# Grouped attention's projections and output as three products of split operands

### Which function is being tuned?

```python
def gqa_qkv(h, prm, pos):
    B, L, _ = h.shape
    p = h @ prm['w_in']                       # 1024 x 1536
    q, k, v = jnp.split(p, [1024, 1280], axis=-1)
    q = rmsnorm_2(q.reshape(B, L, 16, 64), prm['g_q'])
    k = rmsnorm_2(k.reshape(B, L, 4, 64), prm['g_k'])
    v = v.reshape(B, L, 4, 64)
    if pos is not None:
        q, k = axial_rope(q, *pos), axial_rope(k, *pos)
    return q, k, v
...
out_l = latent_attention(q_l, k_l, v_l, k_c, v_c, 0.125).reshape(B, S, 1024) @ prm['w_out']
xl = xl + ga1_l * out_l
```

### Which lines change?

Every product with `gqa_w_in_2` and `gqa_w_out_2` takes split operands. H of this layer is split in Pre (hh, hl), the 20 weight chunks are split as they pass (4 split buffers), and the attention's output is taken out of PSUM twice: ScalarE writes its rounded copy, VectorE, waiting for that copy, the remainder. Scores, exponentials and weighted values are as before.

```diff
@@ Pre.dve (Pre.act likewise)
-            chunks.begin_dve(e, 0, 1)
+            chunks.begin_dve(e, begun, 1)
...
@@ Onto.dve (and Onto.act with parts.act)
+            if self.parts is not None:
+                self.parts.after(e, self.parts.dve, (self.S.name, self.key, f))
             self.one_dve(e, f)
@@ Rows.pe
-                ins = e.matmul(got[tb][:, 0:self.width], self.lhs(k, tb), w[0], k == 0, k == K - 1)
+                out, x = got[tb][:, 0:self.width], self.lhs(k, tb)
+                if len(w) == 2:
+                    e.matmul(out, x[0], w[0], k == 0, False)
+                    e.matmul(out, x[1], w[0], False, False)
+                    ins = e.matmul(out, x[0], w[1], False, k == K - 1)
...
@@ Attention.act, at the end of a round
+            if pair is not None and len(self.pairs[pair][4]) == 2:
+                e.wait_ge(*S.pe.at(("o", pair)))
+                e.activation(self.pairs[pair][4][0], g.banks.of((name, "o", pair))[:, 0:256], ACT.Copy).then_inc(*a.up(("oh", pair)))
@@ Attention.dve, at the end of a round
                 e.wait_ge(*S.pe.at(("o", pair)))
-                e.tensor_copy(self.pairs[pair][4], g.banks.of((name, "o", pair))[:, 0:256]).then_inc(*v.up(("o", pair)))
+                out = self.pairs[pair][4]
+                if len(out) == 2:
+                    e.wait_ge(*S.act.at(("oh", pair)))
+                    e.tensor_tensor(out[1], g.banks.of((name, "o", pair))[:, 0:256], out[0].bitcast(F32), SUB).then_inc(*v.up(("o", pair)))
@@ Heads.act (Heads.dve likewise, ahead of scaled_dve)
             self.taken_act(e, i)
+            self.parts.after(e, self.parts.act, (self.S.name, "item", i))
@@ Gqa.__init__
-        O = self.O = g.sb(st, "gqo", [P, 8, 256])
+        OH = self.OH = g.sb(st, "gqoh", [P, 8, 256], F32R)
+        OL = self.OL = g.sb(st, "gqol", [P, 8, 256], F32R)
+        self.parts = Parts(g, st, S, "gq", 4, 0)
+            hh = g.sb(s1, "gqhh", [P, KT, T], F32R)
+            hl = g.sb(s1, "gqhl", [P, KT, T], F32R)
+            pre.parts = (hh, hl)
@@ Gqa.led_pe
-            ins = e.matmul(self.lead[f], w[0], self.O[:, k, :], k == 0, k == KT - 1)
+            ins = pe_tile(e, self.lead[f], w, (self.OH[:, k, :], self.OL[:, k, :]), k == 0, k == KT - 1)
@@ Gqa.act (Gqa.dve likewise)
-        self.pre.act(e, needs)
+        self.parts.begin_act(e, 0, 2)
+        self.pre.act(e, needs, self.parts, 2)
         self.g.root_table(e)
         self.heads.act(e)
+        self.parts.after(e, self.parts.act, (S.name, "v"))
```

More of the change, by code:

```diff
@@ L829, in pe, with act @@
             self.sums.total_pe(e)
-    def act(self, e, needs, chunks=None):
+    def act(self, e, needs, chunks=None, begun=0):
         g, a, key, c0, c1 = self.g, self.S.act, self.key, self.c0, self.c1
@@ L837, in act @@
         if chunks is not None:
-            chunks.begin_act(e, 0, 1)
+            chunks.begin_act(e, begun, 1)
         if not self.summed:
@@ L841, in act @@
         if chunks is not None:
-            chunks.begin_act(e, 1, 2)
+            chunks.begin_act(e, max(begun, 1), 2)
         for tok in self.ada.ready(self.jshift) + self.ada.ready(self.jscale):
@@ L870, in low, with dve @@
                         SUB).then_inc(*v.up((self.key, "lo", k)))
-    def dve(self, e, needs, chunks=None):
+    def dve(self, e, needs, chunks=None, begun=0):
         g, v, key, c0, c1 = self.g, self.S.dve, self.key, self.c0, self.c1
@@ L881, in dve @@
             self.scaled(e, 0, g.AC)
-            chunks.begin_dve(e, 0, 1)
+            chunks.begin_dve(e, begun, 1)
             self.scaled(e, 1, g.AC)
             self.low(e, 0)
-            chunks.begin_dve(e, 1, 2)
+            chunks.begin_dve(e, max(begun, 1), 2)
         for k in range(0 if chunks is None else 2, KT):
@@ L953, in __init__ @@
         self.specs, self.rhs, self.j, self.sums = specs, rhs, j, sums
-        self.N = c1 - c0
+        self.N, self.parts = c1 - c0, None
     def ready(self):
@@ L1002, in act @@
         for k in range(KT):
+            if self.parts is not None:
+                self.parts.after(e, self.parts.act, (self.S.name, self.key, k))
             self.sums.square_act(e, k, self.g.X[:, k, self.c0:self.c1], [self.S.dve.at((self.key, "x", k))])
@@ L1442, in pe @@
             for tb in range(self.blocks):
-                ins = e.matmul(got[tb][:, 0:self.width], self.lhs(k, tb), w[0], k == 0, k == K - 1)
+                out, x = got[tb][:, 0:self.width], self.lhs(k, tb)
[3 more added lines that the diff above has]
+                    ins = e.matmul(out, x[0], w[1], False, k == K - 1)
+                else:
+                    ins = e.matmul(out, x, w[0], k == 0, k == K - 1)
         ins.then_inc(*p.up(self.key))
@@ L1638, in dve @@
                 e.wait_ge(*S.pe.at(("o", pair)))
-                e.tensor_copy(self.pairs[pair][4], g.banks.of((name, "o", pair))[:, 0:256]).then_inc(*v.up(("o", pair)))
+                out = self.pairs[pair][4]
+                if len(out) == 2:
+                    e.wait_ge(*S.act.at(("oh", pair)))
+                    e.tensor_tensor(out[1], g.banks.of((name, "o", pair))[:, 0:256], out[0].bitcast(F32), SUB).then_inc(*v.up(("o", pair)))
+                else:
+                    e.tensor_copy(out[0], g.banks.of((name, "o", pair))[:, 0:256]).then_inc(*v.up(("o", pair)))
                 g.banks.done((name, "o", pair), v.now())
@@ L2016, in __init__ @@
             pairs.append(([self.Q4[q, h, :] for q in half], [self.KK[q, :] for q in half], T,
-                          [[self.VV[:, tb, q] for tb in range(4)] for q in half], self.OA[:, h, :],
+                          [[self.VV[:, tb, q] for tb in range(4)] for q in half], [self.OA[:, h, :]],
                           [self.FAR[:, 0:256], self.FAR[:, 256:512]], [g.V("sink", h), g.V("sink", h + 4)]))
@@ L2222, in __init__ @@
                               [[self.MV[:, tb, 64 * h:64 * h + 64] for tb in range(nk // P)] for h in two],
-                              OM[:, i // 2, c0:c0 + 256], None, None))
+                              [OM[:, i // 2, c0:c0 + 256]], None, None))
         self.SA = Step(g, "mlaa")
@@ L3172, with __init__ @@
     SLOTS = 4
-    def __init__(self, g, st, S, items):
-        self.g, self.S, self.items, self.n = g, S, items, len(items)
+    def __init__(self, g, st, S, items, parts):
+        self.g, self.S, self.items, self.n, self.parts = g, S, items, len(items), parts
         self.m = g.sb(st, "hdm", [P, self.SLOTS, T])
@@ L3261, in dve @@
             if i < self.n:
+                self.parts.after(e, self.parts.dve, (self.S.name, "item", i))
                 self.scaled_dve(e, i)
@@ L3303, in __init__ @@
         heads = lambda f: [(64 * (8 * (f // 4) + f % 4 + 4 * s), 64 * (8 * (f // 4) + f % 4 + 4 * s) + 64) for s in range(2)]
-        items = [([W(wi, k, 1024 + f * P, ix) for k in range(KT)], lambda k: g.H[:, k, :], K[:, f, :], g.V("gg_k"),
+        self.parts = Parts(g, st, S, "gq", 4, 0)
+        both = lambda k, c0, c1: (hh[:, k, c0:c1], hl[:, k, c0:c1])
+        items = [([W(wi, k, 1024 + f * P, ix) for k in range(KT)], lambda k: both(k, 0, T), K[:, f, :], g.V("gg_k"),
                   slice(256, 512)) for f in range(2)]
-        items += [([(wi, ix, (k * P, k * P + P), heads(f), P, P) for k in range(KT)], lambda k: g.H[:, k, 256:512], Q[:, f, :],
+        items += [([(wi, ix, (k * P, k * P + P), heads(f), P, P) for k in range(KT)], lambda k: both(k, 256, T), Q[:, f, :],
                    g.V("gg_q"), slice(0, 256)) for f in range(8)]
-        self.heads = Heads(g, st, S, items)
-        self.v = Rows(g, S, "v", 4, [W(wi, k, 1280, ix, 256) for k in range(KT)], lambda k, tb: g.H[:, k, tb * P:tb * P + P],
+        self.heads = Heads(g, st, S, items, self.parts)
+        with ExitStack() as s1:
+            hh = g.sb(s1, "gqhh", [P, KT, T], F32R)
+            hl = g.sb(s1, "gqhl", [P, KT, T], F32R)
+            pre.parts = (hh, hl)
+        self.v = Rows(g, S, "v", 4, [W(wi, k, 1280, ix, 256) for k in range(KT)], lambda k, tb: both(k, tb * P, tb * P + P),
                       VV, 256)
@@ L3314, in __init__ @@
             pairs.append(([Q[q, f, :] for q in half], [K[q, f // 4, :] for q in half], T,
-                          [[VV[:, tb, kv + 64 * s:kv + 64 * s + 64] for tb in range(4)] for s in range(2)], O[:, f, :], None, None))
+                          [[VV[:, tb, kv + 64 * s:kv + 64 * s + 64] for tb in range(4)] for s in range(2)],
+                          [OH[:, f, :], OL[:, f, :]], None, None))
         self.SA = Step(g, "gqaa")
@@ L3319, in __init__ @@
                         lambda f: [("gqa_w_out_2", ix, heads(k), (f * P, f * P + P), P, P) for k in range(KT)],
-                        lambda k: O[:, k, :], 17, after)
+                        lambda k: (OH[:, k, :], OL[:, k, :]), 17, after)
+        self.out.parts = self.parts
     def turned(self, pair):
@@ L3350, in pe @@
         self.pre.pe(e)
+        g.ws.begin(self.parts)
         self.heads.pe(e, self.pre.each)
@@ L3357, in pe @@
```

(5 more changed lines are left out.)

### What does the profiler show before the change?

One profiled execution on the slowest core, in us unless ns is written; L12 is line 12 of the kernel. 1 busy time (PEld: TensorE's weight loads), 2 busy tenths in 40 slices (PEclk: granted clock), 3 DMA queues, 4 the chain that ended last, 5 costly groups with the idle time before them and its releaser, 6 DMA issues.

```text
span 2527.9 us, 38834 instructions
## 1 busy us (share of the span) xinstructions
PE 2342.7 (93%) x15014; PEld 1745.8 (69%) x15014; DVE 1760.0 (70%) x3412; ACT 1053.4 (42%) x2068; POOL 338.9 (13%) x534
## 2 busy tenths in 40 slices
PE   7999999799999899989999999999899998998996
PEld 3788887565788799944454577775677775667775
DVE  4875787667756687734758677775688875747895
ACT  4222212224232434423144244442477773446884
POOL 0111110010001011000200233330112210001210
PEclk9999999899999999989998999999899999998998
DMA  8566654242225478711110000000389982126995
GB/s 305 193 207 198 218 191 158 105 142 92 100 67 195 153 245 292 251 55 61 42 43 34 26 3 2 3 2 29 119 295 342 338 299 101 51 84 207 338 335 193
DMA packets 114919, 386.47 MB, mean 153 GB/s; under 512 B 20144, under 2 KB 22320, under 8 KB 114480
## 3 DMA queue, kind: packets, MB, share of 16 engines
q1 hardware_dynamic: 76496, 275.81, 31.3%
q0 software_dynamic: 34848, 95.47, 11.2%
q10 hardware_dynamic: 3392, 12.72, 1.3%
HBM read 389.16 MB, written 26.21 MB: 164 GB/s over the span
## 4 chain that ended last, share of the span: by engine, by line
PE 40%; DVE 11%; DMA 9%; ACT 4%; issue 3%; POOL 1%; DVEq 0%; ACTq 0%; SPq 0%; POOLq 0%
PE ps L144 38%; DMA RG<-in_w 7%; PE ps L147 2%; DVE moe0wl L153 2%; DVE moe1wl L153 2%; DMA AR<-in_a 1%; ACT moe0wh L150 1%; DVE H L161 1%; DVE f2wl L153 1%; ACT moe1wh L150 1%; DVE acc L161 0%; DMA moe0back<-moe_outs 0%; DVE X L161 0%; POOL rwWU L153 0%; DVE moe1xl L153 0%
## 5 line engine op out<-in xcount | busy, mean ns | idle before, releaser
L144 PE MATMUL ps<-H,RG 128*128 128x256 f32 (+2 forms) x1088 | 357.5, 489 | 14.0 <-ACT H L150 14.0
L161 DVE SCALAR_TENSOR_TENSOR acc<-AR,cs,acc 128x512 f32<-128x512 f32 x420 | 295.5, 746 | 45.7 <-DMA AR<-in_a 43.4
L144 PEld LDWEIGHTS ps<-H,RG 128*128 128x128 f32 (+1 forms) x1088 | 205.0, 193 | 149.1 <-issue 132.3
L153 DVE TENSOR_TENSOR moe0wl<-RG,moe0wh 128x1024 fp32r<-128x1024 f32 x144 | 173.4, 1219 | 42.3 <-ACT moe0wh L150 38.9
L150 ACT ACTIVATE moe0wh<-RG 128x1024 fp32r<-128x1024 f32 x144 | 150.9, 1060 | 73.3 <-DMA RG<-in_w 45.1
L200 POOL DMA_DIRECT2D AR<-in_a x152 | 82.1, 540 | 697.1 <-DVE acc L161 509.3
L150 ACT ACTIVATE f1wh<-RG 128x1024 fp32r<-128x1024 f32 x66 | 69.7, 1061 | 230.3 <-PE ps L144 230.2
L153 DVE TENSOR_TENSOR moe1wl<-RG,moe1wh 128x1024 fp32r<-128x1024 f32 x120 | 144.1, 1219 | 25.2 <-ACT moe1wh L150 17.6
L144 PE MATMUL ps<-f1hh,f1wh 128*128 128x512 f32 x352 | 142.4, 405 | 4.6 <-DVE f1hl L153 4.6
L150 ACT ACTIVATE moe1wh<-RG 128x1024 fp32r<-128x1024 f32 x120 | 125.9, 1062 | 49.7 <-DMA RG<-in_w 30.1
L144 PE MATMUL ps<-f1hl,f1wh 128*128 128x512 f32 x352 | 140.7, 400 | 0.0
(11 more groups left out here) (633 smaller groups left out, 5776.3 us busy)
## 6 DMA issues: line engine op xcount, KB each, us to landing
RG<-in_w SPq DMA_DIRECT2D x524, 512.0 KB
AR<-in_a POOLq DMA_DIRECT2D x152, 512.0 KB, 3.8
moe0back<-moe_outs ACTq DMA_DIRECT2D x4, 1024.0 KB, 8.0
CT<-in_consts ACTq DMA_DIRECT2D x1, 2562.0 KB, 14.1
X<-in_x ACTq DMA_DIRECT2D x1, 2048.0 KB, 11.6
moe_rows<-moe0ht POOLq DMA_DIRECT2D x4, 512.0 KB, 5.0
moe1back<-moe_outs ACTq DMA_DIRECT2D x2, 1024.0 KB, 5.9
X<-in_ctx ACTq DMA_DIRECT2D x1, 1024.0 KB, 5.9
```

Of the source, the lines that this page charges most:

```text
L144: return Silent() if self.e is None else self.e.matmul(out, lhs, rhs, start=start, stop=stop, skip_group_check=True)
L153: return Silent() if self.e is None else self.e.tensor_tensor(out, a, b, op)
L161: return Silent() if self.e is None else self.e.scalar_tensor_tensor(out=out, in0=a, scalar=s, in1=b, op0=op0, op1=op1)
```

### How long did it take before?

| | us |
|---|---|
| median of 3 runs (2519.02 to 2533.42) | 2531.17 |
| span of the profiled execution | 2527.9 |
| TensorE busy, whole span | 2342.7 |
| VectorE busy, whole span | 1760.0 |
| ScalarE busy, whole span | 1053.4 |
| grouped attention, from its first product with w_in (2110.7) to its last with w_out (2266.2) | 155.5 |
| split of one chunk elsewhere: ScalarE's copy (moe1wh), mean of one | 1.041 |
| split of one chunk elsewhere: VectorE's remainder (moe1wl), mean of one | 1.217 |

### What was predicted before the run?

TensorE was taken to bound the projections, with VectorE becoming the limit in the head stage after the change. Attention +15, projections +1, output -4 and earlier weights -1 gave +11, or 2542; predicted 2541 us, between 2522 and 2556.

### Did it help?

Change in run time: +0.38%.

The changed kernel takes 2539.99 us (median of 20 runs) against 2528.53 us for the kernel before in the same session; the ratio is 1.0038, 95% interval 1.0021 to 1.0055, so it is some 10 us slower (0.0038 of 2528.53 is 9.6; the two medians lie 11.5 apart).

The account below looks back on a forecast made before the run.

Parts of the forecast that it names:

- the wait in the evicting rounds: Attention: VectorE waits for ScalarE's rounded copy behind exponentials and transposed copies, losing some 2.4 us in each of six rounds.
- three fp32r products are cheaper than one f32 product: Projections, 256 columns: three fp32r cost 0.36 us against 0.43; over 192 units TensorE sheds about 14.5 us.
- VectorE's remainder of 1.22 us per chunk: Head stage: added to VectorE's about 3.0 us per query item it makes 4.25, just today's 4.3.
- +1 was forecast: Projections: attention begins when it did, 2 us either way; entered in the sum as +1 us.
- VectorE is the limit of the whole head stage: Head stage: with the splits of H and the first chunks ahead, VectorE becomes the limit there.
- Attention was forecast at +15: Attention: 14 us lost over six evicting rounds and 1 more for the last two pairs.
- 6 x 2.4 + 1: Attention: some 2.4 us lost in each of six evicting rounds, plus 1 for the last two pairs.
- The 1 us forecast for the last two pairs: Attention: 1 us more lost for the last two pairs, beyond the 14 us of the six evicting rounds.
- The output projection was forecast to give back 4 us: Output projection: the only one to keep its saving from the cheaper products, about 4 us.
- One microsecond for weights fetched earlier: Total: weights fetched earlier take 1 us off the sum.

### Why was the prediction right, and where its terms were off?

The main cause is a wait, not arithmetic. The change lets ScalarE take the rounded copy of each attention output pair out of PSUM, and VectorE, which used to copy the pair by itself and go on, waits for it. ScalarE's copy stands in its program behind two exponentials and two transposed copies of the same round, so VectorE idles 2.16 us. VectorE's weights and maxima and ScalarE's exponentials form the loop that paces the rounds, so a round with an eviction takes 5.35 us in place of 3.11. Putting just this wait into the kernel before, all else in plain f32, gave a ratio of 1.0038, the very ratio of the full change; taking it out of the changed kernel, with VectorE making both halves, gave 0.9997. The forecast was 2541 us, from a sum of +11; measured were 2539.99 us and +9.6 by the ratio (11.5 between the medians). The mechanism it named for the loss, the wait in the evicting rounds, is the one that the runs show.

Point by point:

- That three fp32r products are cheaper than one f32 product at full clock was right: 0.36 us against 0.43 for 256 columns. TensorE's busy time fell by 12.8 us (14.5 forecast).
- That none of this would reach the end in the projections, because VectorE's remainder of 1.22 us per chunk would fill each query item to about the time it already took, was right in kind. Items came 4.04 us apart against 4.31 before (4.25 forecast). With the remainders cut to 8 columns they came 3.72 apart, with them doubled 5.30: VectorE sets the pace. What the items gained was lost ahead of them, in two places that the forecast did not price apart. The split of H and of the first chunks put the first product 2.1 us later. And between VectorE's work on the first key item and on the second query item, which has four remainders of 1.22 in it, 12.0 us passed against 8.5 before (8.2 with the remainders cut to 8 columns). In all the stretch before the first exponential grew by 3.0 us, where +1 was forecast, within 2 either way. In the total that is inside the noise: the kernel with only the projections split had a ratio of 0.9994 (0.9971 to 1.0017).
- That VectorE is the limit of the whole head stage was not right to its end. Over the values TensorE was: it worked from 2167.78 us without a break, and VectorE then waited 3.52 us for it. Its saving of some 2.4 us (32 x 0.074) did not reach the first exponential there either. Part of those products ran at half the clock (below), and TensorE's wait for ScalarE's copies of the values grew from 0.41 to 2.36 us, as two chunk copies of 2.00 us together stand ahead of them in ScalarE's program. That wait is of the same kind as the one in the evicting rounds, and the forecast left it out.
- Attention was forecast at +15 and measured +10.0 (10.4 to the last round, -0.4 behind it). The mechanism held; the size was off in three ways. The loss per evicting round was 2.24 us, not 2.4. The first evicting round had already taken 3.94 before the change, so it lost only 1.41. The sixth eviction falls in the last round. It too came 2.24 us later (2.91 us behind that round's first exponential against 0.67), but TensorE had work without a break there, the first twelve products of the output, so the delay was hidden: from that exponential to the last eviction it was 12.7 us against 13.1, 0.9 less for the twelve shorter products and 0.5 more for the seventh pair, whose wait grew from 0.53 to 1.01. So 4 x 2.24 + 1.41 = 10.4, and 0.4 back, stand in place of 6 x 2.4 + 1. The 1 us forecast for the last two pairs came as 0.5 for each, the second of them in the next term.
- The output projection was forecast to give back 4 us and gave 2.1. Its 50 remaining products did get shorter by 3.7 us (50 x 0.074), but TensorE waited 1.15 us for a bank whose addition stood on VectorE behind two chunk remainders, a wait that the forecast left out, and 0.5 us more for the last pair's remainder (1.01 in place of 0.53).
- One microsecond for weights fetched earlier was not shown: the part of the kernel behind the mixer took 258.3 us against 262.1, but 262.4 in the kernel where VectorE takes both halves, which fetches its weights in the same way. Why this part moves by some 4 us stays open.
- The errors of attention and of the other terms (5 too much for attention; 2, 2 and 1 too little for the projections, the output and the weights) offset each other. That the total came so close is luck; that attention would lose more than the output wins is not.

### What carries over to other kernels?

Before an engine's copy is split over two engines, look at what stands ahead of it in the second engine's program and whether the two engines already form a loop: a 0.4 us copy at the tail of ScalarE's round cost 2.2 us in each evicting round, while VectorE doing both copies itself cost 0.4. When a faster form of a matmul is fed by another engine, add its feed to that engine's work per tile; once the sum reaches the old time per tile, the saving on TensorE is worth nothing. A run that shrinks or doubles the feed shows in one look which engine paces.

### What did the runs show of the hardware?

GpSimd's subtraction of 1024 columns took 2.34 to 2.86 us, VectorE's 1.22, and while it ran VectorE's operations with both inputs in SBUF stalled until it was done: 0.42 us became 2.50, and 0.75 became 2.77 us. Operations beside it with one input in PSUM kept their 0.42. One subtraction with both kinds beside it:

```profile
2156.93 2.53 POOL L153 TENSOR_TENSOR gqwl<-RG,gqwh 128x1024 fp32r<-128x1024 f32 x1 [1.33 <-ACT gqwh L150]
2157.12 0.42 DVE L153 TENSOR_TENSOR hdm<-ps,CT 128x256 f32<-128x256 f32 x1
2157.57 2.17 DVE L153 TENSOR_TENSOR gqk<-gqk,hdm 128x256 f32<-128x256 f32 x1
```

The Trainium skill's page "SBUF — State Buffer", section "Who interferes with whom", says that a VectorE instruction with two SBUF inputs contends with a GpSimd instruction that reads SBUF, by an exclusive lock; the trace with the remainders on GpSimd agrees, with these numbers.

TensorE's granted clock over the head stage was 1.00 before, 0.96 in the changed kernel and 0.86 in the one with doubled remainders, where TensorE waited most. In the changed kernel TensorE ran ahead of VectorE over the query items and then stood idle for 3.65 us. For the first 1.3 us after that the fp32r products of 256 columns came 0.12 us apart (2.4 GHz), for some 3 us then 0.21 (1.2 GHz), and then 0.12 again:

```profile
2167.78 0.36 PE L144 MATMUL ps<-gqwh,gqhh 128*128 128x256 f32 x1 [3.65 <-DVE hdm L153]
...
2170.05 0.41 PE L144 MATMUL ps<-gqwh,gqhh 128*128 128x256 f32 x1
2170.26 0.41 PE L144 MATMUL ps<-gqwh,gqhl 128*128 128x256 f32 x1
...
2182.79 0.42 DVE L153 TENSOR_TENSOR gqq<-gqq,CT 128x256 f32<-128x256 f32 x1 [3.52 <-PE ps L144]
```

TensorE was the limit of that stretch, so by the trace the low clock did cost time there: an estimated 1.5 us, from thirteen products at 0.213 in place of 0.119 us and one plain pair at 0.71 in place of 0.43. No run isolates it.
